# Attention by chunks of three query tiles through all heads, with the output tiles of a chunk finished during the next one

## The edit

Attention goes by chunks of three query tiles: a chunk passes through all four heads before the next begins, so a trio is (chunk, head). Queries of the chunk and keys of the head are loaded for each trio. The norm of a trio's output is done one trio later, inside attention; its mean uses PSUM bank 7, as pv and the output products do. The half tiles of the output product of the first six tiles are formed whole (pool and attention part, eight contraction steps) in turns 18 to 37 and added to the residual in SBUF; for the last three tiles the pool part is formed in turns 6 to 13 and the attention part behind attention. The products of the values are given banks 4 to 7, and the first three of them are put between the last transposes of the input; the squares of the input rows go to SBUF, and the high half of the value weights is made one turn earlier.

```diff
-        mix_r = at("mix_r", 99968, [KD * L])
+        mix_pool = at("mix_pool", 99968, [GROUPS, L])
+        mix_att = [at(f"mix_att{i}", 116608 + i * 6144, [HEADS, 3 * P]) for i in (0, 1)]
...
-        stk = [at(f"stk{i}", off, [2, 3, L], F32R) for i, off in ((0, 0), (1, 41344))]
+        stk_q = [at(f"stk_q{i}", i * 14464, [2, 2, 3 * P], F32R) for i in (0, 1)]
+        stk_k = [at(f"stk_k{i}", i * 14464 + 6144, [2, L], F32R) for i in (0, 1)]
...
+            return 3 * (s // PER) + s % 3
+        def rows_of(s):
+            return ROWS[tile_of(s)]
+        pre_turns = dict(zip((6, 7, 9, 10, 12, 13), range(6)))
+        out_turns = dict(zip((18, 19, 21, 22, 24, 25, 30, 31, 33, 34, 36, 37), range(2 * LAST)))
+        mean_turns = {3 * j + 6: j for j in range(TRIOS - 1)}
+        scale_turns = {3 * j + 7: j for j in range(TRIOS - 1)}
         b7_use = {}
         for s in range(TURNS):
-            if s in half_turns:
-                b7_use["half", half_turns[s]] = len(b7_use)
+            for kind, turns in (("mean", mean_turns), ("pre", pre_turns), ("out", out_turns)):
+                if s in turns:
+                    b7_use[kind, turns[s]] = len(b7_use)
             if s % 3 == 1 and s >= 4:
                 b7_use["pv", (s - 4) // 3] = len(b7_use)
-        assert len(b7_use) == TRIOS + 2 * NT
-        early_subln = {STEPS: (0, 1), STEPS + 1: (2, 3), STEPS + 2: (4, 5)}
-        LATE = 7
-        def o_bank(j):
-            return j % 6 if j < LATE else 7
+        b7_use["mean", TRIOS - 1] = len(b7_use)
...
             sp.wait_ge(proj_done, ITEMS)
-            sp.wait_ge(s_stk[0], 16 * 6)
             load_w_out(0)
+            load_w_out(1)
+            load_x(0)
+            load_x(1)
             sp.wait_ge(pool_done, 3 * GROUPS)
-            load_w_out(1)
-            for n in range(2 * NT):
-                t, half = n // 2, n % 2
-                sp.wait_ge(b7_taken, b7_use["half", n] + 1)
-                sp.dma_start(sums[P * t:P * t + ROWS[t], 512 * half:512 * half + 512], out_half[0:ROWS[t], :]
-                             ).then_inc(s_half, 16)
+            for t in (2, 3, 4):
+                load_x(t)
+            for n in range(6):
+                t, half = LAST + n // 2, n % 2
+                sp.wait_ge(b7_taken, b7_use["pre", n] + 1)
+                sp.dma_start(sums[P * t:P * t + ROWS[t], 512 * half:512 * half + 512], pre_half[half][0:ROWS[t], :]
+                             ).then_inc(s_half[half], 16)
+            for half in (0, 1):
+                sp.wait_ge(s_half[half], 16 * 3)
+            load_x(5)
...
+            for t in range(LAST - 1):
+                store_h2(t)
+            sp.wait_ge(scores, 2 * STEPS)
             load_gate_up(0, 0)
-            sp.wait_ge(scores, 8 * NT)
-            load_gate_up(0, 3)
+            store_h2(LAST - 1)
             sp.wait_ge(pv_third, 3 * TRIOS)
-            sp.dma_start(g2, ln2_g[0, :].partition_broadcast(P)).then_inc(s_g2, 16)
+            sp.dma_start(g2[:], ln2_g[0, :].partition_broadcast(P)).then_inc(s_g2, 16)
+            for t in range(LAST, NT):
+                load_x(t)
...
+            wait_parts(HEADS - 1)
+            load_trio(1)
+            for j in range(2, TRIOS):
+                pool.wait_ge(scores, 6 * (j - 1))
+                load_trio(j)
...
-                    act.activation(two_banks(4 + 2 * (t % 2), R), xt(t)[0:R, :], ACT.Square,
+                    act.activation(x_sq[t % 2][0:R, :], xt(t)[0:R, :], ACT.Square,
                                    accum_out=st[0:R, 0, t:t + 1]).then_inc(ssq, 1)
                 if 1 <= t <= NT:
                     root1(t - 1)
                 if t >= 2:
                     take_hT_hi(t - 2)
-                n = t - (NT - 4)
+                n = t - (NT - 5)
                 if 0 <= n < 4:
                     act.wait_ge(s_wv, 16)
                     act.activation(w_v_hi[:, 2 * n:2 * n + 2, :], w_v[:, 2 * n:2 * n + 2, :], ACT.Copy).then_inc(wv_hi, 1)
...
             def square_o(j):
-                at, W = CHUNK3[j // HEADS]
-                if j >= 2:
-                    act.wait_ge(oms, j - 1)
-                act.activation(o_sq[j % 2][:, 0:W], mixT[:, j % HEADS, at:at + W], ACT.Square).then_inc(osq, 1)
+                c, h = j // HEADS, j % HEADS
+                W = CHUNK3[c][1]
+                act.wait_ge(b7_taken, b7_use["pv", j] + 1)
+                if j:
+                    act.wait_ge(oms, j)
+                act.activation(o_sq[:, 0:W], mix_att[c % 2][:, h, 0:W], ACT.Square).then_inc(osq, 1)
+            def take_mean(j):
+                W = CHUNK3[j // HEADS][1]
+                act.wait_ge(oms, j + 1)
+                if j:
+                    act.wait_ge(o_ready, j)
+                act.activation(o_rt[:, 0:W], PS[:, 7, 0:W], ACT.Copy).then_inc(b7_taken, 1)
             def root_o(j):
                 W = CHUNK3[j // HEADS][1]
-                act.wait_ge(oms, j + 1)
-                if j >= 2:
-                    act.wait_ge(o_ready, j - 1)
-                act.activation(o_rt[j % 2][:, 0:W], PS[:, o_bank(j), 0:W], ACT.Sqrt, bias=eps[:, 0:1]).then_inc(ort, 1)
+                act.wait_ge(b7_taken, b7_use["mean", j] + 1)
+                act.activation(o_rt[:, 0:W], o_rt[:, 0:W], ACT.Sqrt, bias=eps[:, 0:1]).then_inc(ort, 1)
+            def square_h2(t):
+                R = ROWS[t]
+                h2_done(act, t)
+                if t == 0:
+                    act.wait_ge(scores, 2 * STEPS)
+                else:
+                    act.wait_ge(ssq2, t)
+                act.activation(h2_sq[0:R, :], h2[t][0:R, :], ACT.Square, accum_out=st2[0:R, 0, t:t + 1]).then_inc(ssq2, 1)
+            def root_h2(a, b):
+                R = ROWS[a]
+                act.wait_ge(var2, 1 if a == 0 else a - LAST + 2)
+                act.activation(st2[0:R, 2, a:b], st2[0:R, 1, a:b], ACT.Sqrt).then_inc(std2, 1)
             for n in range(4):
                 take_pool(n)
             for s in range(TURNS):
                 turn = 0 <= s - 2 < STEPS
-                for j in early_subln.get(s - 1, ()):
-                    root_o(j)
-                for j in early_subln.get(s, ()):
-                    if j == 0:
-                        act.wait_ge(b7_taken, b7_use["pv", 3 * (HEADS - 1)] + 1)
-                    square_o(j)
                 if s == 1:
                     act.wait_ge(qk_ready, 6 * HEADS)
                 if s == 2:
...
                     take_hi(s - 2, 0)
                 if s < STEPS:
                     exps(s, 0)
+                if s in mean_turns:
+                    take_mean(mean_turns[s])
                 if turn:
                     take_hi(s - 2, 1)
                 if 0 <= s - 1 < STEPS:
...
                 if s < 2:
                     for n in range(4 * s + 4, 4 * s + 8):
                         take_pool(n)
-                if s in half_turns:
-                    take_half(half_turns[s])
+                if s in pre_turns:
+                    take_pre(pre_turns[s])
                 if turn:
                     take_hi(s - 2, 2)
                 if s % 3 == 2 and s >= 5:
                     take_pv((s - 5) // 3)
-            for j in early_subln[STEPS + 2]:
-                root_o(j)
-            square_o(LATE - 1)
-            root_o(LATE - 1)
-            act.wait_ge(b7_taken, len(b7_use))
+                    square_o((s - 5) // 3)
+                if s in mean_turns:
+                    root_o(mean_turns[s])
+                if STEPS <= s < STEPS + 2:
+                    for t in range(LAST - 1):
+                        if (t < 3) == (s == STEPS):
+                            square_h2(t)
+            take_mean(TRIOS - 1)
+            root_o(TRIOS - 1)
+            square_h2(LAST - 1)
+            root_h2(0, LAST)
...
+                t, half = n // 2, n % 2
+                rows = h2[t][:, 512 * half:512 * half + 512]
+                dve.wait_ge(half_done, 6 + n + 1)
+                if half == 0:
+                    dve.wait_ge(s_hx[t], 32 if t == 0 else 16)
+                dve.tensor_tensor(rows, PS[:, 7, :], rows, ALU.add).then_inc(b7_taken, 1)
...
+                if s in scale_turns:
+                    scale_o(scale_turns[s])
+                if s in out_turns:
+                    add_half(out_turns[s])
+            scale_o(TRIOS - 1)
...
+            var_h2(0, LAST)
+            recip_h2(0, LAST)
             dve.wait_ge(s_g2, 16)
-            for t in range(NT):
-                R, b = ROWS[t], t % 2
-                if t and LATE + t - 1 < 3 * HEADS:
-                    scale_o(LATE + t - 1)
-                dve.wait_ge(wo_done, t + 1)
-                dve.wait_ge(h_ready, t + 1)
-                if t >= 2:
-                    dve.wait_ge(s_sums[b], 16 * (t // 2))
-                dve.tensor_tensor(h2[b][0:R, :], two_banks(2 * b, R), hx[b][0:R, :], ALU.add).then_inc(h2_ready, 1)
-                dve.wait_ge(ssq2, t + 1)
```

(185 more changed lines are left out.)

247 lines of the change are left out of this document (108 added, 139 removed).

## The computation

```python
L, H, dh, dv = 1040, 4, 64, 128          # 16 meta tokens + 1024 tokens, D = 1024
hn = rms(h, ln1_g)
q, k, v, p = split(hn @ w_in)            # q, k: heads x 2 maps x 64; v: heads x 128; p: 4 groups x 128
q, k = rope(rms(q, q_norm_g)), rope(rms(k, k_norm_g))
s = q @ k.T * dh ** -0.5                 # for each head and each of the 2 maps
a = softmax(s[0]) - lam * softmax(s[1])
o = rms(a @ v, subln_g) * (1 - lam_init)
pool = (window_mean(p) - p) @ pool_w * pool_scale
h = h + concat(o, pool) @ w_out          # 1024 x 1024
hn2 = rms(h, ln2_g)
aff = softmax(hn2 @ w_router)            # 16 experts; each takes its 130 best tokens
h = h + scatter(gates * swiglu(hn2[idx], w_gate, w_up, w_down))
out = h[16:]
```

## Where the time went without the edit

| What | before |
|---|---|
| timed, median of 3 runs | 1945.91 us |
| the profiled execution | 1948.15 us |
| span of its profile | 1946.3 us |
| TensorE busy (PE) | 1776.2 us, 91% |
| VectorE busy (DVE) | 1543.2 us, 79% |
| ScalarE busy (ACT) | 1314.6 us, 68% |
| GpSimd busy (POOL) | 976.3 us, 50% |

### Profiler output for the unedited kernel

How to read it: one execution, slowest core, us unless ns; L and a number is a source line. 1 busy time by engine, 2 the same in 40 slices (tenths; PEclk the granted TensorE clock), 3 DMA queues, 4 the chain that set the end, 5 groups by cost and what they waited for, 6 DMA issues and landing times.

```text
span 1946.3 us, 38019 instructions
## 1 busy us (share of the span) xinstructions
PE 1776.2 (91%) x15796; PEld 1613.0 (83%) x15796; DVE 1543.2 (79%) x1583; ACT 1314.6 (68%) x1736; POOL 976.3 (50%) x579
## 2 busy tenths in 40 slices
PE   4999878999779619999999999999999999999996
PEld 3798755777645319999999999999999999999995
DVE  5128996888875488888888888889889899888883
ACT  5126656777633307778878878878878778788783
POOL 1045560000002107959568578577587586595581
PEclk9999989999979859999999999999999999999998
DMA  6022266440136409999999999999999999999993
GB/s 200 1 66 66 88 142 158 94 88 23 45 107 208 177 26 320 334 335 328 366 347 366 346 347 351 366 346 368 352 339 368 353 338 373 351 336 376 340 342 79
DMA packets 243226, 484.39 MB, mean 249 GB/s; under 512 B 9296, under 2 KB 28496, under 8 KB 242928
## 3 DMA queue, kind: packets, MB, share of 16 engines
q1 hardware_dynamic: 233968, 452.15, 65.3%
q0 software_dynamic: 9088, 29.83, 7.1%
HBM read 452.19 MB, written 29.75 MB: 248 GB/s over the span
## 4 chain that ended last, share of the span: by engine, by line
PE 63%; DVE 11%; POOL 10%; issue 8%; ACT 6%; DMA 2%; SPq 0%; DVEq 0%; ACTq 0%; POOLq 0%
PE PS L1707 14%; PE PS L1698 14%; PE PS L1701 7%; PE PS L1704 7%; POOL a_bf L681 4%; POOL act_f L680 3%; PE PS L1621 3%; PE PS L1464 3%; PE PS L1449 3%; PE PS L1540 3%; POOL a_hl L688 2%; PE PS L1488 2%; DVE tmp_r L1142 2%; PE PS L1520 2%; ACT w_hi L936 2%
## 5 line engine op out<-in xcount | busy, mean ns | idle before, releaser
L1328 DVE TENSOR_TENSOR w_lo<-raw,w_hi 128x2048 bf16<-128x2048 f32 x384 | 926.8, 2415 | 139.2 <-ACT w_hi L936 132.9
L936 ACT ACTIVATE w_hi<-raw 128x2048 fp32r<-128x2048 f32 x384 | 733.1, 1911 | 39.3 <-PE PS L1707 37.3
L680 POOL TENSOR_TENSOR act_f<-silu,up_s 128x260 f32<-128x260 f32 x128 | 204.2, 1596 | 299.0 <-issue 287.4
L1707 PE MATMUL PS<-x_hl,w_hi 128*128 128x260 f32 x2048 | 308.6, 292 | 0.0
L688 POOL TENSOR_TENSOR a_hl<-act_f,a_hl 128x260 fp32r<-128x260 f32 x128 | 287.0, 2257 | 26.4 <-ACT a_hl L959 26.4
L1698 PE MATMUL PS<-x_hl,w_hi 128*128 128x260 f32 x2048 | 291.0, 284 | 2.7 <-DVE x_hl L1364 1.2
L1698 PEld LDWEIGHTS PS<-x_hl,w_hi 128*128 128x128 f32 x2048 | 263.7, 189 | 3.9 <-DVE w_lo L1328 1.8
L1707 PEld LDWEIGHTS PS<-x_hl,w_hi 128*128 128x128 f32 x2048 | 259.9, 189 | 0.0
L681 POOL TENSOR_TENSOR a_bf<-silu,up_s 128x260 bf16<-128x260 f32 x128 | 230.7, 1803 | 0.0
L945 ACT ACTIVATE low_sum<-PS 128x260 f32<-128x260 f32 x320 | 122.9, 384 | 124.2 <-PE PS L1707 123.9
L1701 PE MATMUL PS<-x_bf,w_lo 128*128 128x130 bf16 x2048 | 164.4, 222 | 0.0
(11 more groups left out here) (198 smaller groups left out, 3076.2 us busy)
## 6 DMA issues: line engine op xcount, KB each, us to landing
raw<-in_w_gate SPq DMA_DIRECT2D x64, 2048.0 KB, 11.4
raw<-in_w_up SPq DMA_DIRECT2D x64, 2048.0 KB, 9.9
raw<-in_w_down SPq DMA_DIRECT2D x64, 2048.0 KB, 9.1
stk<-parts POOLq DMA_DIRECT2D x24, 520.0 KB, 9.4
w_raw<-in_w_in SPq DMA_DIRECT2D x12, 512.0 KB, 4.4
parts<-stage SPq DMA_DIRECT2D x16, 346.0 KB, 3.0
w_out_r<-in_w_out SPq DMA_DIRECT2D x2, 2048.0 KB, 19.7
sums<-out_half SPq DMA_DIRECT2D x16, 256.0 KB, 2.0
```

The costliest lines, as they stand in the source:

```text
L680: pool.tensor_tensor(act_f[u][:], gate[:], up_s[u][:], ALU.mult).then_inc(a_mul, 1)
L936: act.activation(w_hi[n % CUT][:], raw[g % RAW][:, :, 256 * u:256 * u + 256], ACT.Copy).then_inc(hi_ready, 1)
L1328: dve.tensor_tensor(w_lo[n % CUT][:], raw[g % RAW][:, :, 256 * u:256 * u + 256], w_hi[n % CUT][:].bitcast(F32), ALU.subtract).then_inc(lo_ ...
L1707: ins = pe.matmul(PS[:, b + 1, 0:2 * CAP], hi[:, k, two], of_hl[:, k, :], start=False, stop=ends and k == KD - 1, skip_group_check=True)
```

## On the chip

The edit cost 1.7% of the run time.

The changed kernel takes 1979.3 us (median of 4 runs, 1977.83 to 1983.74) against 1946.24 us for the kernel before in the same comparison: ratio 1.0173, 95% interval 1.0155 to 1.0191. It is 33 us slower, outside the predicted range of 1927 to 1963 us. The profiled execution has a span of 1978.2 us, before 1946.3 us.

What follows compares the result with a forecast made beforehand. TensorE was taken to bound attention where it has filler, the step chain elsewhere, and TensorE again behind attention. Attention +50, tail -43 and values -7 us sum to 0: no measurable change, 1944 us, range 1927 to 1963.

Steps and rivals of the forecast that it cites:

- the norm would cost 1 to 3 us in each trio that no product hides, 10 us in all: In eleven attention trios: reciprocals (2.3 us each) and 1.3 us table loads each way, moved from the tail, add 10 us.
- Where no product hides them: In attention trios without product work to cover them, reciprocals and table loads cost 1 to 3 us each.
- The moved products: In attention, six trios get 16 contraction steps: five grow 6 to 7 us, to about 28, the last by 6: 40 us.
- The tail: Behind attention: 12 groups, 41 us of TensorE, leave; with added set-up behind the last pv product, 43 us shorter.
- The values: Value product before attention: starting the first tile between the last transposes hides one tile and a bit, about 7 us.
- bank 7 as a point of hand-over: In attention, TensorE waits for shared PSUM bank 7: 2 us in nine trios, 1962 us; chance of slower overall 0.38.
- A higher clock in the last trios: In the last attention trios, a higher clock may give 2 us back.
- the length of a trio without filler: In attention, 512 to 534 us: nearly 22 us, 16.3 busy on TensorE, bounded by the maximum, exponential and difference chain.

## Review

### Why the prediction was wrong

The forecast was no measurable change, 1944 us with a range of 1927 to 1963 us; measured were 1979.3 us against 1946.24 us. The main cause is the normalisation of the heads' outputs, put inside attention once per trio, together with the places that it leaves to the other work of TensorE. With it left out of eleven of the twelve trios, by which the contraction steps of the output product also return to all gaps between transposes, the changed kernel takes 1944.3 us, 0.998 times the kernel before, and the whole loss is gone. From the seventh step's row maximum to the last one the norm and its order hold 38.6 of the 69.9 us by which attention grew.

- **The step that failed: the norm would cost 1 to 3 us in each trio that no product hides, 10 us in all.** It cost 38.6 us. With the square root replaced by a function that needs no table load, attention was 7.0 us shorter; with the reciprocal (2.54 us on VectorE) out as well, another 13.1 us; without the rest of the norm another 3.5 us (252.7 to 249.2 us). The last 15.1 us came with the order of TensorE's work that the norm brings: the mean takes the first gap between transposes and the contraction steps are grouped behind it. With the norm out but the steps left in those places the kernel took 1959.1 us, 1.0044 times the kernel before; with the steps spread over all gaps 0.998 times. In the timed runs that is some 12 us, and 2.9 of the 15.1 us stand in two trios without any output half, where the granted clock was lower (0.85 and 0.76 against 0.92). These shares hold in this order of removal, as the parts overlap. The prediction had counted the reciprocals and loads, but not that they stand in line in the order of engines whose row maxima and exponentials form the step chain, nor that the places of the filler change.
- **"Where no product hides them".** The trios in which TensorE also forms two halves of the output product, with eight contraction steps each, were taken as TensorE's alone, 28 us. They took 31.2 us with the norm and 27.4 us without it, where TensorE was busy the whole 27.4 us. So their size was right for a kernel without the norm. With it only the table loads were hidden there (0.0 us won without them); the reciprocal cost 1.5 us and the places of the steps 1.7 us in each.
- **The moved products: 40 us on attention.** From the first row maximum to the end of the last pv product (the product with the values) attention took 276.2 us before and 355.8 us after, and 317.4 us in the changed kernel without the norm. Of the 41.2 us that are left without the norm 5.4 us stand in the first two trios (52.4 against 47.0 us before), which hold no moved product, and 35.8 us are for the products: the term was right within some 4 us. With the norm in, leaving 41 us of contraction steps out saved only 11.3 us of span, as the norm's chain stands close behind them.
- **The tail: 43 us shorter.** From the end of the last pv product (561.7 us before, 636.1 us after) to the transposes of the logits it fell from 103.8 to 63.6 us, by 40.2 us. The mechanism held, and the term was 3 us too large.
- **The values: about 7 us earlier.** Their product ended 5.2 us earlier (89.4 against 94.6 us), and the first row maximum came 5.2 us earlier. The term was 2 us too large. The product started 6.8 us earlier, and the low half of its weights, on which the prediction put the limit, held it up by only 0.4 us.
- **Not foreseen: the first two trios, 5.1 us longer.** Queries and keys are now loaded per trio, and transfers issued at the same time competed with those of the second trio. With the output weights and the residual rows loaded after them the two trios took 45.6 us instead of 52.1 us; in the kernels where these loads were left alone they took 49.1 to 52.4 us.
- **The way to the slower side that was named: bank 7 as a point of hand-over, 2 us in each of nine trios, 1962 us.** From step 6 on TensorE waited 3.7 us for VectorE to free the bank and 2.4 us for ScalarE. Freeing the bank before the reciprocal took the 3.7 us out and changed attention by 0.4 us, to the longer side. So this wasn't it, although the time did end on that side. It becomes a limit only with less filler: with the attention steps left out of the halves TensorE waited 12.4 us for the bank, behind the reciprocal.
- **A higher clock in the last trios, 2 us back.** The granted clock did rise in the trio from step 30 on (0.85 before, 1.00 after), but over the whole execution it was 0.964 before and 0.956 after, and no run separates what it gave. The prediction also read the length of a trio without filler, nearly 22 us, off a window that it had chosen itself; between row maxima it is 22.7 us.

The prediction's sum was 50 - 43 - 7 = 0. With measured sizes it is 79.6 us more from the first row maximum to the last pv product (38.4 norm and its order, 35.8 products, 5.4 first two trios), 40.2 us less in the tail, 5.2 us less ahead of attention and 2.3 us less in the experts: 31.9 us more.

### What to carry to other kernels

Work that moves from a tail into a loop is to be priced by its place in the order of each engine there, not by its busy time alone: a 2.54 us reciprocal and two 1.28 us table loads, put ahead of a row maximum and an exponential of the step chain, gave back 2.8 to 4.4 of their 5.1 us in each of the first three trios that have the norm, although these engines were only three quarters busy there, and 1.5 us in trios where TensorE had twice the filler. Where the last wait is shared by filler and chain, each hides the other: taking 41 us of filler out gave 12.5 us of attention, taking the norm and its order out gave 38.6 us. And when a new user of a bank takes the first gap between dependent groups, look at what stood in that gap before; here, with the norm out, moving the filler out of it cost some 12 us.

### What the runs showed of the hardware

- A change of ScalarE's table between the exponential and the root cost the 1.28 us of the load and nothing measurable around it: the work ahead of a load ended 0.02 us before it, and the exponential behind started 0.02 us after it. The Trainium skill, page "ScalarE: Activation LUTs", section "What ACT_TABLE_LOAD costs", adds a drain of about 1380 ns to each switch, which this trace doesn't show.
- The granted clock of TensorE was 1.00 in the trio where it was busy for 28.8 of 31.2 us, and 0.79 in the trio from 412.75 us, where it was busy for 19.1 of 24.8 us. Two kernels that differ only in where the filler of other turns stands got 0.92 and 0.85 in the same trio without filler (steps 15 to 17).
- One kernel varies with the clock that it is granted: the thirteen executions of the kernel before in the last comparison took 1945.16 us at a mean granted clock of 0.966 and up to 1954.24 us at 0.952.
- Transfers issued as attention starts (two of 2 MB for the output weights, then residual rows) competed with those of the second trio: with them issued later the first two trios were 6.5 us shorter together. The chain that ended last has 16.77 us for the second trio's keys, where a load of keys lands in 8.2 us in the median of the whole run.
